# Gate behind the weighted exps, three out projections in the first unit, and GpSimd making the product of x and norm for keys and values

**Profile.** How to read it: one execution, slowest core, us unless ns; L and a number is a source line. 1 busy time by engine, 2 the same in 40 slices (tenths; PEclk the granted TensorE clock), 3 DMA queues, 4 the chain that set the end, 5 groups by cost and what they waited for, 6 DMA issues and landing times.

```text
span 2788.6 us, 42077 instructions; the slowest of 8 cores (2760.0 to 2788.6 us)
## 1 busy us (share of the span) xinstructions
PE 2464.5 (88%) x14246; PEld 1156.0 (41%) x14246; DVE 1630.5 (58%) x3398; ACT 1173.2 (42%) x1577; POOL 46.2 (2%) x86
## 2 busy tenths in 40 slices
PE   3899999999998999999999878888888888888885
PEld 1454444444445444444444433333333443333332
DVE  2847656676437676666775255555555445555555
ACT  3424332344234234322344355555455455555542
POOL 0000000000010000000000000000000000000000
PEclk8999999999999999999999979999999999999997
DMA  9945555242344455544432611122214222222211
GB/s 205 163 129 121 129 113 124 70 108 79 115 138 130 107 127 143 139 126 134 108 114 70 219 45 63 76 91 91 88 65 151 91 107 91 91 91 91 91 61 76
DMA packets 48622, 304.97 MB, mean 109 GB/s; under 512 B 6240, under 2 KB 6240, under 8 KB 27232
## 3 DMA queue, kind: packets, MB, share of 16 engines
q1 hardware_dynamic: 39312, 232.56, 24.0%
q0 software_dynamic: 9104, 69.74, 13.3%
HBM read 276.32 MB, written 95.68 MB: 133 GB/s over the span
## 4 chain that ended last, share of the span: by engine, by line
PE 64%; DVE 17%; issue 8%; DMA 7%; ACT 4%; DVEq 1%; SPq 1%; ACTq 0%; POOL 0%; POOLq 0%
PE pb L72 39%; PE pq L72 20%; PE pv L72 4%; DVE P L93 3%; DMA stg<-adaT 3%; DVE hb L102 2%; DVE xb L102 2%; DVE sS L99 2%; DVE xsq L93 2%; DMA wz<-adaT 1%; ACT L78 1%; DMA xs_d<-xb 1%; DVE m L93 1%; DVE stg L102 1%; PE ps L72 1%
## 5 line engine op out<-in xcount | busy, mean ns | idle before, releaser
L72 PE MATMUL pb<-hb,wu 128*128 128x512 bf16 (+2 forms) x2304 | 477.3, 364 | 11.5 <-DVE hb L102 6.3
L72 PE MATMUL pb<-hb,wz 128*128 128x512 bf16 (+2 forms) x2304 | 472.8, 364 | 8.3 <-ACT ub L78 5.0
L72 PE MATMUL pb<-mb,wo 128*128 128x512 bf16 (+1 forms) x2176 | 456.1, 371 | 0.5 <-DVE mb L93 0.5
L78 ACT ACTIVATE zb<-pb,bias_sb 128x512 bf16<-128x512 f32 (+2 forms) x288 | 178.1, 654 | 581.0 <-PE pb L72 524.0
L78 ACT ACTIVATE P<-ps 128x1024 bf16<-128x1024 f32 x256 | 251.2, 1021 | 332.4 <-PE ps L72 332.2
L72 PEld LDWEIGHTS pb<-hb,wu 128*128 128x128 bf16 x2304 | 218.3, 98 | 259.8 <-issue 22.7
L72 PEld LDWEIGHTS pb<-hb,wz 128*128 128x128 bf16 x2304 | 218.2, 98 | 250.7 <-issue 11.1
L72 PEld LDWEIGHTS pb<-mb,wo 128*128 128x128 bf16 x2176 | 209.0, 98 | 244.9 <-issue 5.2
L78 ACT ACTIVATE ub<-pb,asw 128x512 f32<-128x512 f32 (+2 forms) x288 | 187.3, 657 | 292.1 <-PE pb L72 245.1
L72 PE MATMUL pq<-m,wo 128*128 128x512 bf16 x1024 | 267.5, 410 | 3.4 <-DVE m L93 2.4
L72 PE MATMUL pq<-hb,wq 128*128 128x512 bf16 x1024 | 251.5, 386 | 15.3 <-DVE hb L102 12.4
(11 more groups left out here) (113 smaller groups left out, 1933.7 us busy)
## 6 DMA issues: line engine op xcount, KB each, us to landing
stg<-adaT SPq DMA_DIRECT2D x96, 512.0 KB, 4.9
xs_d<-xb SPq DMA_DIRECT2D x43, 1024.0 KB, 4.7
xb<-xs_d SPq DMA_DIRECT2D x38, 1024.0 KB, 7.2
xb<-xs_d SPq DMA_DIRECT2D x16, 2048.0 KB, 8.3
xb<-xf SPq DMA_DIRECT2D x16, 1024.0 KB, 7.8
y<-xb SPq DMA_DIRECT2D x11, 1024.0 KB, 4.0
stg<-xs_d SPq DMA_DIRECT2D x10, 1024.0 KB, 7.3
wz<-adaT SPq DMA_DIRECT2D x16, 512.0 KB, 26.9
```

Of the source, the lines that this page charges most:

```text
L72: return Issued(self, self.eng and self.eng.matmul(*a, **k))
L78: return Issued(self, self.eng and self.eng.activation(*a, **k))
```

**Starting point.**

- median of 3 runs: 2790.3 us (2787.6 to 2802.65)
- profiled execution: 2790.38 us, span of its slowest core 2788.6 us
- spans of the cores: 2760.0 to 2788.6 us, granted PE clock 0.959 to 0.961
- busy, share of the span: PE 88%, PEld 41%, DVE 58%, ACT 42%, POOL 46.2 us
- chain that ended last: PE 64%, DVE 17%, issue 8%, DMA 7%, ACT 4%
- PE busy, 1200 to 1500 us: 296.88 of 300
- PE busy, 2300 to 2600 us, in steps of 100: 83.05, 83.22, 82.56

**Reference program.**

```python
def shared_kv_blocks(x, c_act, kv_norm_g, kv_ada_w, kv_ada_b, w_kv):
    shift, scale = jnp.split(c_act @ kv_ada_w + kv_ada_b, 2, axis=-1)
    hk = modulate(rmsnorm(x, kv_norm_g), shift, scale)
    kv = (hk @ w_kv).reshape(B, S, 2, N_KV_HEADS, HEAD_DIM)
...
def swa_sink_mixer(h, kb, vb, pos_bias, mask, w_in, sinks, w_out):
    q, z = jnp.split(h @ w_in, 2, axis=-1)
...
        s = jnp.einsum('bqhgd,bkhd->bhgqk', qn, kn).astype(jnp.float32) + pos_bias
...
        p = p / (jnp.sum(p, axis=-1, keepdims=True) + jnp.exp(sink - m))
        return jnp.einsum('bhgqk,bkhd->bqhgd', p.astype(vn.dtype), vn)
...
    return (o * jax.nn.silu(z)) @ w_out
```

**Patch.** In the first half: the 24 columns go in items 2 to 6, five each and four in the last. The merges of the start stand between the u projections of the halo and of item 1. The scale and shift columns lie in `wzf` in reverse order, so that each shift column takes the place of a scale column that is done early; the shift columns are made from 0 up. GpSimd's load of the second merge's weights waits for item 1's x.

In the second half: PE runs out projections 0 and 1 ahead of unit 1's scores and out projection 2 behind them; the transposes of units 0 and 3 move behind the scores of the next unit; the statistics of items 2 to 8 move from the end of the item into unit 0 of the next. VectorE runs the gate of a unit behind the weighted exps of the next unit (units 0 and 3: one unit later, 7: behind the units), and the `hb` of items 2 to 8 later. The product for keys and values loses its scale, which goes into ScalarE's copy, and for items 1 to 7 it is made by GpSimd.

```diff
 def ada_chunks(n):
-    if 2 <= n <= 7:
-        first, many = 24 + 4 * (n - 2), 4
-        return list(range(first, first + many))
+    if 2 <= n <= 6:
+        return list(range(24 + 5 * (n - 2), min(48, 29 + 5 * (n - 2))))
...
             for g in (3, 2, 1, 0):
+                pe_u(pe, 0, g)
                 if g > 0:
                     pe_merge(pe, 0, g - 1, 0)
+                pe_u(pe, 1, g)
+                if g > 0:
                     pe_merge(pe, 0, g - 1, 1)
-                pe_u(pe, 0, g)
-                pe_u(pe, 1, g)
...
                 s = SLOT[g]
+                if s == 1:
+                    pool.wait_ge("d_x11", 1)
...
             for q in range(8):
-                sp.dma_start(out=wzf[:, q * 1024:(q + 1) * 1024], in_=adaT[SCALE + q]).then_inc("d_w%d" % q, SCALE + q, 16)
-            for q in range(7, -1, -1):
+                sp.dma_start(out=wzf[:, (7 - q) * 1024:(8 - q) * 1024], in_=adaT[SCALE + q]).then_inc("d_w%d" % q, SCALE + q, 16)
+            for q in range(8):
                 sp.wait_ge("v_mac", SCALE + q)
-                sp.dma_start(out=wzf[:, q * 1024:(q + 1) * 1024], in_=adaT[SHIFT + q]).then_inc("d_w%d" % q, SHIFT + q, 16)
+                sp.dma_start(out=wzf[:, (7 - q) * 1024:(8 - q) * 1024], in_=adaT[SHIFT + q]).then_inc("d_w%d" % q, SHIFT + q, 16)
...
                 for u in range(8):
+                    if u == 0:
+                        if n > 0:
+                            pe_out(pe, n - 1, 0)
+                            pe_out(pe, n - 1, 1)
+                        pe_scores(pe, n, 1)
+                        if n > 0:
+                            pe_out(pe, n - 1, 2)
+                        pe_pv(pe, n, 0)
+                        if 0 < n < 8:
+
+                            pe_bstats(pe, n + 1)
+                        continue
                     if u < 7:
                         pe_scores(pe, n, u + 1)
+                    if u in (1, 4):
+                        pe_tr(pe, n, u - 1)
                     if u == 4 and n == 7:
                         pe_bbias(pe, 3, 0)
-                    for half in range(2):
-                        if u < 4 and n > 0:
-                            pe_out(pe, n - 1, 2 * u + half)
-                        if u >= 4 and n < 15:
-                            pe_q(pe, n + 1, 2 * (u - 4) + half)
-                        if half == 0:
-                            pe_pv(pe, n, u)
-                            if u == 6 and n > 8:
-                                pe_bstats(pe, ("f", n - 1))
-                    pe_tr(pe, n, u)
+                    if u < 4 and n > 0:
+                        pe_out(pe, n - 1, 2 * u + 1)
+                    if u >= 4 and n < 15:
+                        pe_q(pe, n + 1, 2 * (u - 4))
+                    pe_pv(pe, n, u)
+                    if u == 6 and n > 8:
+                        pe_bstats(pe, ("f", n - 1))
+                    if u < 3 and n > 0:
+                        pe_out(pe, n - 1, 2 * u + 2)
+                    if u >= 4 and n < 15:
+                        pe_q(pe, n + 1, 2 * (u - 4) + 1)
+                    if u != 3:
+                        pe_tr(pe, n, u)
...
-                if n < 7:
-                    pe_bstats(pe, n + 2)
...
         def act_hk(act, n, c):
 
-            act.wait_ge("v_nk", (n, c))
+            act.wait_ge("v_nk" if n < 1 else "g_nk", (n, c))
...
-            act.activation(out=hkv(n, c), in_=src, func=AF.Identity, bias=mods[:, 96 + c:97 + c]).then_inc("a_hk", (n, c))
+            act.activation(out=hkv(n, c), in_=src, func=AF.Identity, bias=mods[:, 96 + c:97 + c],
+                           scale=gs[:, 32 + c:33 + c]).then_inc("a_hk", (n, c))
...
+                    if u == 0 and 0 < n < 8:
+                        act_brs(act, n + 1)
...
-                    if n < 14:
+                    if 7 <= n < 14:
                         act_brs(act, n + 2)
...
-            dve.scalar_tensor_tensor(out=xc, in0=xc, scalar=gs[:, 32 + c:33 + c], in1=rs[:, :T], op0=ALU.mult,
-                                     op1=ALU.mult).then_inc("v_nk", (n, c))
+            dve.tensor_tensor(out=xc, in0=xc, in1=rs[:, :T], op=ALU.mult).then_inc("v_nk", (n, c))
...
+        H_EARLY = ((0, 1), (2, 3), (4, 5), (6, 7), (), (), (), ())
+        H_LATE = ((), (0, 1), (2, 3, 4), (5, 6, 7), (), (), (), ())
...
                 for u in range(8):
-                    if u > 0:
+                    if u in (1, 4):
                         dve_bm(dve, n, u - 1)
-                    if u < 4 and n > 0:
-                        dve_bres(dve, n - 1, 2 * u)
+                    if u == 4 and n == 7:
+                        dve_bbias(dve, 3, 0)
+                    if n > 0:
+                        for c in ((0, 1, 2), (3,), (5,), (7,))[u] if u < 4 else ():
+                            dve_bres(dve, n - 1, c)
                     dve_post(dve, n, u)
-                    if u < 4 and n > 0:
-                        dve_bres(dve, n - 1, 2 * u + 1)
                     if u < 7:
                         dve_pT(dve, n, u + 1)
-                    if u < 4 and n < 15:
-                        dve_bh(dve, n + 1, 2 * u)
-                        dve_bh(dve, n + 1, 2 * u + 1)
-                    if u == 4 and n == 7:
-                        dve_bbias(dve, 3, 0)
-                    if u in (4, 5) and n < 7:
-                        for c in range(4 * (u - 4), 4 * (u - 4) + 4):
-                            dve_nk(dve, n + 1, c)
+                    if u not in (0, 3, 7):
+                        dve_bm(dve, n, u)
+                    if n > 0 and u in (1, 2):
+                        dve_bres(dve, n - 1, 2 * u + 2)
+                    if n < 15:
+                        for c in (H_LATE if 0 < n < 8 else H_EARLY)[u]:
+                            dve_bh(dve, n + 1, c)
...
+            for n in range(1, 8):
+                for c in range(8):
+
+                    pool.wait_ge("a_rs", ("b", n, 1))
+                    pool.wait_ge("v_h", ("b", n, c))
+                    xc = xn[:, c * 512:(c + 1) * 512]
+                    pool.tensor_tensor(out=xc, in0=xc, in1=rs[:], op=ALU.mult).then_inc("g_nk", (n, c))
```

More of the change, by code:

```diff
@@ L111 @@
           "v_bm v_y v_ident v_asw "
-          "g_const d_init d_cr0 d_cr1 d_x00 d_x01 d_x10 d_x11 d_s00 d_s01 d_s10 d_s11 d_w0 d_w1 d_w2 d_w3 d_w4 d_w5 d_w6 d_w7 d_g0 d_g1 "
+          "g_const g_nk d_init d_cr0 d_cr1 d_x00 d_x01 d_x10 d_x11 d_s00 d_s01 d_s10 d_s11 d_w0 d_w1 d_w2 d_w3 d_w4 d_w5 d_w6 d_w7 d_g0 d_g1 "
           "d_t0 d_t1 d_a0 d_a1 d_b0 d_b1 d_b2 d_b3 d_z0 d_z1 d_z2 d_z3 d_o0 d_o1 d_o2 d_o3 d_o4 d_o5 d_o6 d_o7 "
@@ L556, in act_start @@
             for g in (3, 2, 1, 0):
+                act_u(act, 0, g)
                 if g > 0:
                     act_merge(act, 0, g - 1, 0)
+                act_u(act, 1, g)
+                if g > 0:
                     act_merge(act, 0, g - 1, 1)
-                act_u(act, 0, g)
-                act_u(act, 1, g)
             for g in (3, 2, 1, 0):
@@ L620, in dve_mac @@
                                      accum_out=mods[:, col:col + 1]).then_inc("v_mac", col)
-            if col % 8 == 7 and col != SHIFT + 7 or col == SHIFT:
-                c0 = col - col % 8
+            if col % 8 == 7:
+                c0 = col - 7
                 dve.wait_ge("v_mac", col)
@@ L752, in dve_start @@
                     dve_add(dve, 1)
-                dve_mac(dve, SCALE + q, wzf[:, q * 1024:(q + 1) * 1024], "d_w%d" % q, SCALE + q)
+                dve_mac(dve, SCALE + q, wzf[:, (7 - q) * 1024:(8 - q) * 1024], "d_w%d" % q, SCALE + q)
             dve_h(dve, 0)
@@ L761, in dve_start @@
                 if g > 1:
-                    for q in range(4 * (g - 2) + 3, 4 * (g - 2) - 1, -1):
-                        dve_mac(dve, SHIFT + q, wzf[:, q * 1024:(q + 1) * 1024], "d_w%d" % q, SHIFT + q)
+                    for q in range(4 * (3 - g), 4 * (4 - g)):
+                        dve_mac(dve, SHIFT + q, wzf[:, (7 - q) * 1024:(8 - q) * 1024], "d_w%d" % q, SHIFT + q)
             for g in (3, 2, 1, 0):
@@ L888, in gpsimd_a @@
             for g in (3, 2, 1, 0):
-                pool.wait_ge("v_mac", SHIFT + 2 * g)
+                pool.wait_ge("v_mac", SHIFT + 7 - 2 * g)
                 pool.dma_start(out=wz[:, g * 4096:(g + 1) * 4096], in_=awz[0, g]).then_inc("d_z%d" % g, 0, 16)
@@ L1228, in act_brs @@
                 act.wait_ge("v_h", ("b", key - 1, 7))
-                if key - 1 < 8:
-                    act.wait_ge("v_nk", (key - 1, 7))
+                if key == 1:
+                    act.wait_ge("v_nk", (0, 7))
+                elif key - 1 < 8:
+                    act.wait_ge("g_nk", (key - 1, 7))
             elif isinstance(key, tuple) and key[1] > 8:
@@ L1238, in act_hk @@
         def act_hk(act, n, c):
-            act.wait_ge("v_nk", (n, c))
+            act.wait_ge("v_nk" if n < 1 else "g_nk", (n, c))
+            act.wait_ge("v_gs", 4)
             act.wait_ge("p_stat", ("b", n))
```

**Forecast.** VectorE's order was taken to set the first half of an attention item, while TensorE alone could be quicker. Terms 50 + 6 + 4 + 1 + 25 + 6.8 - 14 = 79 off 2790.4 gave 2711 us, range 2685 to 2765.

**Effect.** Run time went down by 2.7%.

The changed kernel takes 2718.6 us where the kernel before takes 2790: a ratio of 0.973, 95% interval 0.967 to 0.980. Runs in which one half of the chip ran at a lower clock are left out everywhere. The forecast was 2711, range 2685 to 2765. The total came out near; items 1 to 6, which were to bring about half of it, won half of what was forecast for them.

What follows compares the result with a forecast made beforehand.

Steps and rivals of the forecast that it cites:

- the order of the first half: Items 1 to 7, up to the first q projection: it ends at 30.0 instead of 35.5, 5.5 us saved each.
- The wait of 2.2 before unit 3's transposes: Items' first half: TensorE, ahead of VectorE, waits some 2.2 us for `otm` of unit 3.
- the signs that the prediction named for being wrong: `P` or `hb` long beside POOL, copies waiting for POOL, q projection near t = 35, first merges ending later.
- signs for being right: Among them: item 2 67 to 69 long, gate waits under 40, no `xsq` wait or slow out projection in items 1 to 7.
- GpSimd's 2 an item: Items 0 to 6: GpSimd's products delay VectorE by 2 us an item, 14 in all; far end 18 an item.
- GpSimd holds VectorE: Rival, chance 0.14: each of 56 products stops `hb` or `P` for its whole 1.15 us, 64 given back: 2761.
- the slow out projection's extra 1.8 should go with it: Unit 0, items 1 to 7: idle time of 2.3 in three pieces, not 4.00 in one, ends the slow out projection.
- an unknown of 0 to 1.8: Wait before unit 3's transposes: a fallen clock may cost 0 to 1.8 us in each of 14 items, 0 to 25.
- the second half's 2.8: Items 1 to 6, second half: with the eight products off VectorE, two waits of 1.54 go; 2.8 us saved an item.
- only the moved waits go: Rival, chance 0.20: hand-offs eat the new order's savings; product 22, second halves 18 and merge 6.8 leave 47: 2743.
- Items 9 to 14: 3.6 us saved each, 1.0 before the first q projection, 2.6 after; first out projection still starts at 4.8, behind `rs`.
- the ends: Item 0 wins 4 us, mainly the product's waits; item 15 wins 3.6; the start 0, between 5 lost and 10 gained.

Runs made afterwards that it cites:

- the fourth run: The changed kernel with GpSimd starting its products only after the item's last `hb`: 2707 us, ratio 0.9707.
- the filled run: The changed kernel with matmuls whose results nobody uses put into TensorE's idle time in items 1 to 7: 2714.0 us, ratio 0.9725.
- the third run: The changed kernel with the product for keys and values back on VectorE, behind the gate of units 4 and 5: 2698 us, ratio 0.9666.
- the fifth run: The changed kernel with three GpSimd fills of an unread buffer in place of each product, writes alone: 2701 us, ratio 0.9667.
- sixth run: The kernel of the third run with the statistics in unit 0 for items 8 to 14 too: about 2663 us, ratio 0.9536.
- second run: The changed kernel without GpSimd's 56 products, x not multiplied by the norm in items 1 to 7: 2705 us, ratio 0.9688.
- the eleventh: The kernel of the seventh with unit 0's statistics ahead of out projection 2 and the first `hb` between residuals 1 and 2: ratio 0.9490.
- the seventh: The kernel of the sixth run with residual 0 between the two halves of unit 0's `P`: about 2646 us, ratio 0.9469.
- ninth: The kernel of the seventh with the product on GpSimd behind each h chunk, as in the change: ratio 0.9548.
- tenth: The kernel of the seventh with the product on GpSimd behind the item's last h chunk: ratio 0.9486.

**Why the prediction was right and wrong, step by step.**

*Right: the order of the first half.* "The first q projection ends at 30.0 instead of 35.5" is what the fourth run shows where GpSimd stays out of that half and the clock at full speed, 30.1. The wait of 2.2 before unit 3's transposes is 2.03 there.

Of the signs that the prediction named for being wrong two came: `P` and `hb` long beside a POOL row, and the q projection still near t = 35. Item 2 is 72.4 long, not 67 to 69, and a slow out projection (3.54) is still there. Other signs for being right came: the gate's waits at 11.8, none for `xsq` in items 1 to 7, the one for `rs`, the merge. The order of the first half was right; two terms of its sum failed.

*Wrong: GpSimd's 2 an item.* The forecast put four or five of the eight products beside VectorE's critical stretch and took about half of those as harmless. In item 2 of after four of VectorE's instructions there are stopped: two halves of `P` by 0.47 and 0.46 (1.75 and 1.74 in place of 1.28) and two `hb` by 1.0 each (3.07 and 3.08 in place of 2.07). That is 2.9, all of it between unit 2 and the first q projection, and the filled run measured 3.0. An `hb` that is stopped loses two thirds of a product (1.0 of 1.5). Some 0.8 more is lost in the second half (18.1 from q0 to the key projection, 17.3 in the third run), where the matmuls behind the longer waits run at the lower clock (1771.64 and 1772.88 above: 1.44 in place of 0.85, 2.47 in place of 1.89): 3.8 in all, as the third run has it. The rival "GpSimd holds VectorE" had the mechanism, with 64 in all where some 23 were measured. The Trainium skill (SBUF — State Buffer, "Who interferes with whom") says that of a VectorE instruction with two SBUF inputs and a GpSimd one that reads SBUF the later waits until the earlier has ended. By that rule the trace agrees: `hb` of 1.75 behind a product, and no effect of the writes in the fifth run.

*Wrong: "the slow out projection's extra 1.8 should go with it".* Three short pieces took the place of one long one, and the clock fell all the same, in all of items 1 to 7. The filled run gives the price at this place: 1.5, q0 33.1 in place of 34.6. The prediction had the clock as an unknown of 0 to 1.8 at another place, the wait before unit 3's transposes; there it fell too, once GpSimd had made the wait 3.50. So the 2.6 that q0 lacks (34.6 against 30.0 + 2) are 1.0 of GpSimd and 1.5 of clock, and with 0.4 of the second half they make nearly all of what items 1 to 6 fell short by, 3.1 each.

*Wrong in its cause: the second half's 2.8.* The size is near (q0 to the key projection 20.5 before, 18.1 after: 2.4). But the prediction had VectorE freed of the product as its reason, and the gate's place does it alone (17.3 in the third run, with the product on VectorE). So the 22 in the rival "only the moved waits go" were not the product's to give.

*Items 9 to 14* came out at 3.0 against 3.6, the wait for `rs` included: the prediction saw it coming and counted it as 4.8 that stay. What it did not say is that they need not stay (sixth run).

*Too small: the ends.* Item 0 won 7.2, not 4: the prediction said that TensorE "waits for the chain anyway", and the gate stood in that chain as well (its waits there are 7.3 in all before, 3.2 after). Item 15 won 7.4, not 3.6, its longest wait for the gate falling from 3.7 to 1.3, since it has no q projections to cover such a wait. The 3.8 of the start and the 1.7 of the head are not told from what the cores differ by, so it stays open whether the start won anything; which of its edits would have was not tried. Together 14 more than predicted, 9 of them in items 0 and 15.

So the total was near by luck, as errors of both signs met: the forecast had 19 too much in items 1 to 6 and 3 in items 9 to 14, against 4 too little at the start, 7 in the head and item 0, and 4 in item 15.

**What to carry over.**

Moving work to an idle engine is worth what the busy one was losing on the path, and that has to be separated from what a new order gives: here the gate's place gave what the second half won, and the move took some 23 back. Before work goes to GpSimd, list what VectorE runs beside it by where its inputs lie, and put each collision at the rest of the GpSimd instruction, on VectorE's critical stretch above all. Where one wait is split into several short ones, count the clock as not yet saved, and look at the neighbouring stage for the wait of the same kind (the statistics of the last layer) that the change leaves.

**What was not expected of the hardware.**

The same three idle pieces before out projection 2 left it at the full clock in one item and at the lower one in another of the same run (second run, items 3 and 4):

```profile
1804.99 3.05 PE L72 MATMUL pq<-m,wo 128*128 128x512 bf16 x8 [1.07 <-DVE xb L102]
```

```profile
1872.89 1.89 PE L72 MATMUL pq<-m,wo 128*128 128x512 bf16 x8 [1.07 <-DVE xb L102]
```

0.76, 0.52 and 1.07 of idle time stand before both, the clock is at its upper level through the z projections ahead of them, and q0 differs by 1.7 (31.8 and 30.1). Over the runs it was slow in items 1 to 7 of the changed kernel, in most of these items of the second, third, fifth and sixth, in two of the eleventh, in one of the fourth, and in none of the seventh, ninth and tenth, where the third piece is 0.15, or of the filled one. What decides it when the pieces are equal stays open.

A product of two 128x512 float tensors on GpSimd took 1.27 where VectorE was not ahead of it with two SBUF inputs (1758.16 above), and 1.64 to 1.71 where it was; the forecast took 1.15. The Trainium skill (GPSIMD Engine Reference, "Elementwise — side-by-side cycle accounting") puts an element at about 2.6 cycles, an estimate of 1.1 for 512; the row is the higher by some 0.15.
